# Interleaving the compressed blocks' first layer with the units of the input product

## The edit

The 8 `cmp` units and the two gates units become entries of one list with the 22 blocks, and each engine walks that list. Each `cmp` unit follows one of the blocks 6 to 9 and 14 to 17. Its products are turned round: the gathered blocks are stationary (high and low part side by side, 128 columns) and the weights move, 256 columns each; the two parts are added afterwards by a product with a constant matrix (`cmp_fold`). The gates come after block 17; the gates' rows, the second layer, the compressed scores and softmax are done beside the last eight blocks, 18 to 21 and 10 to 13. The input product's banks become a ring of three instead of four. Four splits of the output product's weights, made before the sparse attention so far, are made beside its items 8, 9, 16 and 17.

```diff
+IN_ORDER = [("block", b) for b in range(6)]
+for _i, _b in enumerate((6, 7, 8, 9, 14, 15, 16, 17)):
+    IN_ORDER += [("block", _b), ("cmp", _i)]
+IN_ORDER += [("gates", 0), ("gates", 1)] + [("block", b) for b in (18, 19, 20, 21, 10, 11, 12, 13)]
...
+NSA_SPLITS = [8, 9, 16, 17]
...
-STAGES = [("in", 24, 24), ("cmp", 8, 0), ("out", 8, 8), ("xkv", 16, 16), ("xq", 8, 8), ("xo", 8, 8),
+STAGES = [("in", 32, 24), ("out", 8, 8), ("xkv", 16, 16), ("xq", 8, 8), ("xo", 8, 8),
...
+            def cmp_unit(r, n):
+                w, uu = divmod(n, 4)
+                if uu == 0:
+                    pe.wait_ge(op_lo, R0["cmp"] + w + 1)
+                    if w:
+                        pe.wait_ge(hid_rows, 1)
+                pe.wait_ge(w_lo_made, r + 1)
+                for i in range(4):
+                    g, at = 2 * (w * 16 + 4 * uu + i) * GW, r % RING * UNIT + 2 * i * P
+                    for m, wt in enumerate((w_hi, w_lo)):
+                        last = nc.tensor.matmul(bank[3][:, 0:2 * P], g_hl[:, g:g + 2 * GW], wt[:, at:at + 2 * P],
+                                                start=uu == 0 and i == 0 and m == 0, stop=uu == 3 and i == 3 and m == 1)
+                last.then_inc(w_used, 1)
...
+            def cmp_hidden(w):
+                pe.wait_ge(hid_rows, w + 1)
+                pe.wait_ge(fold_made, 1)
+                for f in range(2):
+                    at = (2 * w + f) * GW
+                    last = nc.tensor.matmul(bank[4][:, at:at + GW], cmp_hT[:, (2 * w + f) * P:(2 * w + f + 1) * P], cmp_fold[:],
+                                            start=f == 0, stop=True, skip_group_check=True)
+                last.then_inc(hid_turned, 1)
...
+            i = 0
+            for r, (kind, n) in enumerate(IN_ORDER):
+                if kind == "cmp":
+                    cmp_unit(r, n)
+                    continue
+                if i >= 3 and (kind, n) != ("gates", 1):
+                    pe.wait_ge(evacuated, IN_EVACUATED[i - 3])
+                if kind == "gates":
+                    gates_unit(r, n, in_bank(i))
+                    if n == 0:
+                        continue
+                else:
+                    unit(r // RING, r % RING, in_bank(i), range(KC), h_hi, h_lo, True, True, made=R0["mix"] if r == 0 else None)
+                if r == 0:
+                    feature_sum("mix")
+                if i < 22 and values_of(i - 1) is not None:
+                    in_values(values_of(i - 1))
+                if IN_SLOTS[i] == ("block", 14):
+                    cmp_hidden(0)
+                elif kind == "gates":
+                    cmp_hidden(1)
+                elif IN_SLOTS[i] == ("block", 18):
+                    gates_turn()
+                elif IN_SLOTS[i] == ("block", 19):
+                    cmp_project()
+                elif IN_SLOTS[i] == ("block", 10):
+                    cmp_scores()
+                elif IN_SLOTS[i] == ("block", 11):
+                    gate_columns()
+                i += 1
...
-            for w in range(2):
-                pe.wait_ge(op_lo, R0["cmp"] + w + 1)
-                for uu in range(4):
-                    pe.wait_ge(w_lo_made, U0["cmp"] + 4 * w + uu + 1)
-                    for i in range(4):
-                        g = (w * 16 + 4 * uu + i) * GW
-                        for f in range(2):
-                            at = uu * UNIT + (2 * i + f) * P
-                            nc.tensor.matmul(bank[2 * w + f][:, 0:2 * GW], w_hi[:, at:at + P], g_hl[:, 2 * g:2 * g + 2 * GW],
-                                             start=uu == 0 and i == 0, stop=False, skip_group_check=True)
-                            last = nc.tensor.matmul(bank[2 * w + f][:, 0:GW], w_lo[:, at:at + P], g_hl[:, 2 * g:2 * g + GW],
-                                                    start=False, stop=uu == 3 and i == 3, skip_group_check=True)
-                    last.then_inc(w_used, 1)
...
-            cmp_scores()
             for s in range(NI + 3):
                 if s < NI:
                     nsa_scores(s)
                 if s == 1:
                     cmp_turn()
+                if s < 2:
+                    in_values(4 + s)
                 if 0 <= s - 2 < NI:
...
+                if s in NSA_SPLITS:
+                    split("out", 0, 4, NSA_SPLITS.index(s))
...
+            for r, (kind, n) in enumerate(IN_ORDER):
+                if r + 2 < len(IN_ORDER):
+                    split("in", 0, 4, r + 2)
+                if r == 0:
+                    root("mix")
+                if kind == "block" and n in (5, 6):
+                    w = n - 5
+                    act.wait_ge(gathered, w + 1)
+                    nc.scalar.activation(g_parts[:, w, :, 0], g_raw[:].rearrange("p (j n) -> p j n", n=GW), ACT.Copy).then_inc(op_hi, 1)
+                if kind == "cmp" and n % 4 == 3:
+                    hidden_rows(n // 4)
+                if kind == "block" and 14 <= n < 18:
+                    act.wait_ge(conv_in, n - 13)
+                    nc.scalar.activation(cut(qk, n - 14), cut(qk, n - 14), ACT.Silu, bias=col("conv_b", n - 14)).then_inc(acted_mix, 1)
+                    if n == 15:
+                        hidden(0)
+                if (kind, n) == ("gates", 1):
+                    hidden(1)
+                    act.wait_ge(evacuated, IN_EVACUATED[IN_SLOTS.index(("gates", 1))])
+                    nc.scalar.activation(gsb[0:24, :], gsb[0:24, :], ACT.Sigmoid).then_inc(gates_in, 1)
+                if kind == "block" and 18 <= n < 22:
+                    act.wait_ge(evacuated, IN_EVACUATED[IN_SLOTS.index((kind, n))])
+                    nc.scalar.activation(cut(mo, n - 18), cut(mo, n - 18), ACT.Sigmoid).then_inc(acted_mix, 1)
+                    if n == 18:
+                        act.wait_ge(m_abs, 2)
+                        steps.done(nc.scalar.activation(ml_rows[4], ml_rows[4], ACT.Exp, scale=-1.0))
+                        nc.scalar.activation(ml_rows[4], ml_rows[4], ACT.Ln, bias=const("one", 4)).then_inc(m_soft, 1)
+                if (kind, n) == ("block", 11):
+                    act.wait_ge(k_add, 4)
+                    nc.scalar.activation(cmp_p, cmp_p, ACT.Exp).then_inc(k_exp, 1)
...
+            def hidden_bias(w):
+                dve.wait_ge(hid_turned, w + 1)
+                V.tensor_copy(cmp_h[:, 2 * w * GW:(2 * w + 2) * GW], bank[4][:, 2 * w * GW:(2 * w + 2) * GW]).then_inc(hid_bias, 2)
...
+                if values_of(i - 2) is not None:
+                    turn_in_values(values_of(i - 2))
+                if kind == "block" and n == 15:
+                    hidden_bias(0)
+                elif kind == "block" and n == 19:
+                    gates_by_token()
+                elif kind == "block" and n == 20:
+                    cmp_tables()
+                elif kind == "block" and n == 21:
                     gate_rows_2()
-                if u == 3 or u == 7:
-                    dve.wait_ge(w_used, U0["cmp"] + u + 1)
-                    hidden_bias(u // 4)
-            V.tensor_reduce(of_group[:], ident.rearrange("p (c j) -> p c j", j=32), AX.X, add).then_inc(k_group, 1)
-            dve.wait_ge(cmp_proj, 1)
-            V.tensor_copy(kc[:, 0:NCMP], bank[4][:, 0:NCMP]).then_inc(cmp_out, 1)
-            dve.wait_ge(k_group, 1)
-            values = bank[5][:, 0:P].rearrange("p (h d) -> p h d", d=DH)
-            for c in range(4):
-                last = V.tensor_scalar(v_cmp[:].rearrange("p (h c d) -> p h c d", c=4, d=DH)[:, :, c], values, of_group[:, c:c + 1], None, mult)
-            last.then_inc(cmp_out, 1)
-            dve.wait_ge(m_col, 1)
-            V.tensor_copy(ml_col[:], bank[6][:, 0:8 * TB]).then_inc(m_colout, 1)
-            for u in (6, 7, 8, 9):
-                split("cmp", 0, 4, u + 2)
-
-
-            dve.wait_ge(toep_in, 16)
+                elif kind == "block" and n == 11:
+                    cmp_add()
+                elif kind == "block" and n == 12:
+                    dve.wait_ge(m_col, 1)
+                    V.tensor_copy(ml_col[:], bank[7][:, 0:8 * TB]).then_inc(m_colout, 1)
+                elif kind == "block" and n == 13:
+                    cmp_scale()
+                i += 1
...
             for s in range(NI + 6):
                 if s < NI:
                     nsa_add(s)
-                if s == 0:
-                    cmp_scale()
                 if 0 <= s - 1 < NI:
                     nsa_scale(s - 1)
+                if s < 2:
+                    turn_in_values(4 + s)
+                if s in NSA_SPLITS:
+                    split("out", 0, 4, NSA_SPLITS.index(s))
```

More of the change, by code:

```diff
@@ L727, in _ @@
[L727 to L735, removed]
@@ L748, in _, with in_values @@
[L748 to L754, removed]
+            def in_values(idx):
+                pe.wait_ge(v_ready, idx + 1)
+                if idx >= 2:
+                    pe.wait_ge(v_stored, idx - 1)
+                if idx == 1:
+                    pe.wait_ge(bias_sb, 1)
+                if idx == 2:
```

(173 more changed lines are left out.)

209 lines of the change are left out of this document (31 added, 178 removed).

## The computation

```python
(nq, kc, vc, ksl, vsl, kwn, vwn, gt, mq, mk, mv, mi, mf, mo) = jnp.split(h @ w_in, IN_OFFSETS, axis=-1)

def compress_blocks(kv, pos, w1, w2):
    ...
    blocks = jnp.concatenate([c[:, :, :-1], c[:, :, 1:]], axis=3) + pos
    hid = jax.nn.silu(blocks.reshape(B, H, -1, CMP_BLOCK * DH) @ w1)
    return hid @ w2

# in native_sparse_attention, for each block of 128 queries
s_c = jnp.einsum('bhgtd,bhcd->bhgtc', qc, k_cmp).astype(jnp.float32) + head_bias(d_c)
p_c = masked_softmax(s_c, d_c >= 0)
o_c = jnp.einsum('bhgtc,bhcd->bhgtd', p_c.astype(v_cmp.dtype), v_cmp)
...
return gc[..., 0:1] * o_c + gc[..., 1:2] * o_s + gc[..., 2:3] * o_w
```

## Where the time went without the edit

| what | before |
| --- | --- |
| median of three runs | 2872.45 us (2869.44 to 2874.33) |
| the profiled execution | 2871.18 us, its span 2869.3 us |
| TensorE (PE) busy | 2792.5 us, 97% |
| VectorE (DVE) busy | 1457.3 us, 51% |
| ScalarE (ACT) busy | 1075.7 us, 37% |
| mean granted TensorE clock | 0.981 |
| PE share of the chain that ended last | 93% |

### Profiler output for the unedited kernel

How to read it: one execution, slowest core, us unless ns; L and a number is a source line. 1 busy time by engine, 2 the same in 40 slices (tenths; PEclk the granted TensorE clock), 3 DMA queues, 4 the chain that set the end, 5 groups by cost and what they waited for, 6 DMA issues and landing times.

```text
span 2869.3 us, 56414 instructions
## 1 busy us (share of the span) xinstructions
PE 2792.5 (97%) x23490; PEld 2659.7 (93%) x23490; DVE 1457.3 (51%) x1916; ACT 1075.7 (37%) x1586; POOL 243.9 (9%) x196
## 2 busy tenths in 40 slices
PE   7988998999999999999999999999999999999997
PEld 7975897999999999998789999999999987999997
DVE  6566573454424544337865443344444367544433
ACT  3247443432323323236743232224433246423221
POOL 2000200100000000005820000000000000100000
PEclk9959999999999999999989999999999999999999
DMA  5230131232233232332112323343233332132232
GB/s 185 89 103 2 61 131 45 74 103 97 91 98 96 89 102 93 96 98 67 45 52 96 102 95 94 99 139 117 91 100 96 96 133 89 60 103 95 93 94 70
DMA packets 75163, 263.98 MB, mean 92 GB/s; under 512 B 8389, under 2 KB 8517, under 8 KB 74753
## 3 DMA queue, kind: packets, MB, share of 16 engines
q1 hardware_dynamic: 69408, 248.93, 27.0%
q10 hardware_dynamic: 4608, 8.39, 0.8%
q0 software_dynamic: 992, 4.42, 0.4%
HBM read 253.29 MB, written 8.42 MB: 91 GB/s over the span
## 4 chain that ended last, share of the span: by engine, by line
PE 93%; DVE 3%; ACT 2%; issue 1%; DMA 0%; SPq 0%; POOLq 0%; POOL 0%; DVEq 0%; ACTq 0%
PE bank L491 81%; PE bank L1015 2%; PE bank L542 1%; PE bank L606 1%; PE bank L1155 1%; PE bank L721 1%; PE bank L1175 1%; PE bank L792 1%; PE bank L997 1%; PE bank L807 0%; DVE w_lo L1720 0%; PE bank L783 0%; PE bank L1187 0%; ACT n_p L1387 0%; PE bank L841 0%
## 5 line engine op out<-in xcount | busy, mean ns | idle before, releaser
L491 PE MATMUL bank<-h_hi,w_hi 128*128 128x256 f32 x4720 | 928.7, 278 | 0.0
L491 PE MATMUL bank<-h_hi,w_lo 128*128 128x256 f32 x4720 | 920.8, 276 | 0.0
L491 PE MATMUL bank<-h_lo,w_hi 128*128 128x256 f32 x4720 | 920.1, 276 | 0.0
L1720 DVE TENSOR_TENSOR w_lo<-w_raw,w_hi 128x1024 fp32r<-128x1024 f32 x468 | 580.8, 1243 | 368.7 <-ACT w_hi L1231 190.8
L491 PEld LDWEIGHTS bank<-h_hi,w_hi 128*128 128x128 f32 x4720 | 713.0, 188 | 9.8 <-issue 8.1
L491 PEld LDWEIGHTS bank<-h_hi,w_lo 128*128 128x128 f32 x4720 | 712.2, 188 | 0.0
L491 PEld LDWEIGHTS bank<-h_lo,w_hi 128*128 128x128 f32 x4720 | 711.3, 188 | 0.0
L1231 ACT ACTIVATE w_hi<-w_raw 128x1024 fp32r<-128x1024 f32 x468 | 477.1, 1050 | 254.0 <-PE bank L491 179.0
L1740 DVE TENSOR_TENSOR t<-bank,rB 128x512 f32<-128x512 f32 x260 | 179.2, 691 | 510.4 <-PE bank L491 510.3
L491 PE MATMUL bank<-a_hi,w_hi 128*128 128x256 f32 x1716 | 334.3, 276 | 0.0
L491 PE MATMUL bank<-a_lo,w_hi 128*128 128x256 f32 x1716 | 334.0, 276 | 0.0
(11 more groups left out here) (322 smaller groups left out, 2633.6 us busy)
## 6 DMA issues: line engine op xcount, KB each, us to landing
w_raw<-in_w_gu SPq DMA_DIRECT2D x220, 512.0 KB, 3.2
w_raw<-in_w_dn SPq DMA_DIRECT2D x80, 512.0 KB, 3.6
w_raw<-in_w_dn SPq DMA_DIRECT2D x40, 384.0 KB, 3.2
w_raw<-in_w_pw SPq DMA_DIRECT2D x24, 512.0 KB, 3.3
w_raw<-in_w_in SPq DMA_DIRECT2D x22, 512.0 KB, 3.6
w_raw<-in_w_xkv SPq DMA_DIRECT2D x16, 512.0 KB, 3.2
w_raw<-in_w_kv SPq DMA_DIRECT2D x16, 512.0 KB, 3.3
stick_qkv<-t ACTq DMA_DIRECT2D x24, 256.0 KB, 2.0
```

Of the source, the lines that this page charges most:

```text
L491: last = nc.tensor.matmul(dst[:, c:c + HALF], w, o[:, at + c:at + c + HALF], start=start and c == 0, stop=stop, skip_group_check=True)
L1720: V.tensor_tensor(cut(w_lo, slot, UNIT), cut(w_raw, slot, UNIT), cut(w_hi, slot, UNIT).bitcast(f32), sub).then_inc(w_lo_made, 1)
```

## Timing with the edit

New time over old: 0.9964, so close to no change.

The changed kernel takes 2860.68 us against 2870.22 us before, medians of 20 runs each: a ratio of 0.9964, 95% interval 0.9949 to 0.9979. It is faster, by a third of what was forecast. The profiled execution took 2860.94 us, its span is 2859.1 us; TensorE is busy for 2776.4 us (97%), VectorE for 1456.9, ScalarE for 1075.5; the mean granted clock is 0.989.

What follows compares the result with a forecast made beforehand. TensorE bounds the kernel nearly everywhere except between input product and first sparse attention items. There 54.8 - 7 - 14 = 34 us go; 1 to 4 and 1 to 3 us come back, net 30 us: 2842 us, range 2831 to 2855.

Steps and rivals of the forecast that it cites:

- The direction and its reason: Between input product and sparse attention: work moved among the product's units makes the kernel faster by over 0.2%, chance 0.96.
- what is left of the handover: From the product's last unit to the second item's addition: eviction, value copy, scaling and two additions remain, about 7 us.
- what the product pays: In the input product: 14 us of added TensorE work, plus 1 to 3 us for late splits.
- what the attention pays: In the sparse attention: the four weight splits moved there give back 1 to 4 us.
- The first layer: Inside the input product: 64 compressed products of 256 columns take TensorE 7.2 us.
- 14 us of new TensorE work: In the input product: compressed products 7.2 us, score products 3.4 to 6.7, projections, folds and turns about 2.5.
- late splits: In the input product: splits delayed behind the convolution's and the softmax's VectorE work give back 1 to 3 us.
- both have room: Among the product's units: VectorE, busy 9.22 of 20 us, and ScalarE, busy 4.61, can take the moved work.
- The way to slower: TensorE pauses at the new handover, clock stays half over 50 us of attention: about 2885 us; slower had chance 0.02.

## Looking back

### Why the prediction was wrong

The forecast was 2842 us, 30 us less than before; measured were 9.5 us less in the medians. The direction and its reason held: the handover shrank because its work moved among the product's units. Three of the sum's terms were too small: what is left of the handover, what the product pays, and what the attention pays. They are short by about 4, 12 and 3 us of the 20 us that are missing.

**What makes the kernel faster.** Between the input product's end and the attention's first value product lay 57.2 us, at a mean clock of 0.53: the compressed blocks' first layer as 128 products over 27.1 us, then projections, softmax and four weight splits. In the changed kernel that handover is 13.4 us. The first layer now costs some 7.6 us of TensorE at nearly full clock, with half as many products. The forecast had this right, with 7.2 us. How much of the saving is owed to the new form of the products and how much to their place inside the product isn't shown: no run had the new form behind the product, or the old one inside it. The softmax's part is smaller: with it alone put back behind the product the handover grew by 5.3 us and the attention ended 2.5 us later. The alternation of compressed units with blocks made no difference on balance: with the eight units in a row inside the product the attention ended at 275.1 us, against 274.9 us. But in the row too a silu ahead of the high copies in ScalarE's queue held TensorE up, for 7.0 us, so what the alternation is worth by itself stays open.

**The term that failed most: what the product pays.** The forecast put 14 us of new TensorE work and 1 to 3 us of late splits into the product, since VectorE was busy for 9.22 of 20 us and ScalarE for 4.61. The product grew by 28.4 us: 15.8 us of work (near the forecast), 7.6 us in which TensorE stood idle, 5.0 us of lowered clock. The step that failed is "both have room". The busy share was an average over plain blocks (beside the convolution blocks VectorE was busy for 15.62 of 20 us already before), and room in time is no room in order. Beside the convolution blocks ScalarE's in-order queue held the high copies of the next weights behind a silu that waited for VectorE's taps, and VectorE then waited for those copies, 6.9 us between 80 and 120 us. This is the largest single cause of the shortfall, 6.5 of some 20 us, shown by moving the silu alone two entries later in ScalarE's queue: VectorE's wait fell to 0.7 us, TensorE's idle time in that stretch from 4.9 us to none, and the product ended at 170.0 instead of 176.5 us, about 1.7 us of that by a clock that no longer fell behind the stall. That VectorE had too much work there, the rival, is excluded by its 21.50 us of work in the 23.6 us that were left.

The other idle time, 2.7 us from 47.0 to 61.5 us, lies where VectorE gathers the compressed keys and values (2.73 us of copies for each of the two) ahead of the next splits. It was gone with the eight compressed units taken from between the blocks and put in a row behind the convolution blocks. So it too goes with the alternation: a compressed unit gives TensorE 0.95 us of products and needs a high copy and a split as a block's unit does, which gives it about 5.5 us.

The lowered clock, 5.0 us, stood in three stretches. In the first (0.94, from 61.5 to 88.8 us) and the second (0.95, from 118.9 to 152.9 us) it stood right behind a wait of TensorE, of 2.7 and of 3.4 us, and with the wait gone it read 1.00: the first with the compressed units in a row, the second with the silu two entries later. The third, from 152.9 us on, begins with the 64 short score products. It read 0.93 in the changed kernel and with the silu later, but 1.00 in three kernels that put back the splits, put back the softmax or held back GpSimd's addition. Its cause stays open.

**The handover.** The forecast left 7 us from the product's end to an addition that it called the second item's (it is the third's, the first with 256 columns); it came to 11.0 us. The step that failed is that VectorE's work there takes as long as it did before. VectorE's two scalings of the first item took 4.14 us, where they had taken 0.60: they stood while GpSimd added a mask of 128x2048 for 4.52 us. GpSimd starts that addition by the product's end, and the change brought the attention's first item under it. With the addition held back by one item the pair took 0.61 us, and a later pair 3.16 us. The Trainium skill, "SBUF — State Buffer", section "Who interferes with whom", says that a VectorE instruction in a two-port mode and GpSimd exclude one another for a whole instruction, and that `tensor_scalar` is among those that can enter such a mode. By that rule the pair ends just after GpSimd's addition, and the trace agrees, with 0.3 us. The kernel before seems to have paid the same toll elsewhere: its four splits took 7.56 us in the chain under the same addition, against 4 x 1.24 us by their mean.

**The attention.** The four splits moved there were priced at 1 to 4 us; the attention took 85.0 us instead of 79.4, and with the splits alone moved back out 78.1 us, while the handover then took 7.6 us more. So the splits cost what they had cost ahead of the attention, within 1 us. The step that failed: VectorE and ScalarE at 14.8 of 20 us were read as having room, while each item is a chain TensorE, VectorE, ScalarE, TensorE, in which a copy of 1.05 and a split of 1.24 us delay the item. TensorE waited for ScalarE's copy of the turned weights for 11.3 us in the attention, against 6.5 us before and 6.8 us with the splits out.

**The way to slower** that was named, a clock at half over 50 us of attention, didn't come: the clock did fall, to 0.67 over the handover's 13.4 us and 0.77 from 190 to 200 us, but read 1.00 from 200 us on and 0.97 over the whole attention.

Together, from the trace: -54.8 + 11.0 for the handover up to the same addition, +28.4 for the product, +5.5 from that addition to the attention's end, about -9.9 us. Forecast were -54.8, +7, +14 and +4, the last for the late splits of the product and the splits in the attention together.

### What to carry to other kernels

Work that is put beside a busy TensorE has to be priced in the order of each in-order queue: follow one weight unit through its high copy and its split, and look for an instruction ahead of them that waits for the other engine. A mean busy share of under one half, taken from another stretch at that, says nothing on it. Where two engines serve each other and TensorE, let the consumer whose result isn't needed yet run some entries later than its producer; that alone ended the product 6.5 us earlier here. A unit that gives TensorE few products still needs its whole copy and split. And when a stage is drawn forward, look at what a third engine does at that moment.

### What the runs showed of the hardware that was not expected

- GpSimd's addition of 128x2048 (4.5 us) held up some of VectorE's instructions for most of the time that both overlapped: scalings of 0.60 us for a pair took 4.14 us, a pair of 0.73 us took 3.16 us, and four splits of two SBUF operands took 7.56 us and, with them put back ahead of the attention, 8.92 us, under an addition that itself took 4.86 instead of 4.52 us. With the softmax put back behind the product, two multiplications of 128x16 (0.39 us together) took 2.14 us under it. VectorE's additions with one operand in PSUM took 0.28 us under it as without it, and a reciprocal of 128x2 took 0.16 us both ways.
- In the kernel before, the granted clock fell behind a wait of 2.6 us (148 to 151 us) and read 0.50 to 0.55 in every 10 us from 150 to 210 us, then 1.00; from 160 to 170 us TensorE was busy for 10.00 of 10 us. In the changed kernel it fell behind waits of 2.7 and 3.4 us too, but the 20 us around read 0.91 and 0.92 and the next stretch 1.00. Why it stayed low in the one and not in the other, no run here tells.
